# Depthwise convolution on TensorE: blocks of eight time steps by 16 channels in place of four by 32

## What was changed

A group of 32 channels is now two halves of 16 channels, each with eight time phases on the partitions and 256 columns. Each half takes five shifts, so a group is ten matmuls of 256 columns in place of nine of 512. WB grows from 36x32 to 80x16 columns, and the copies into and out of this layout are eight DMAs in place of four. The layer norm's scale and bias now differ between the halves, so its ScalarE instructions are twice as many with half the columns.

```diff
-    j = 4 * (q - 8) + k - m + 30
+    j = 8 * (q - 4) + k - m + 30
...
-                    w = WB[(4 * st + gl) % 4].rearrange("p (q m) c -> p q (m c)", m=4)
-                    for s_ in (range(5) if half == 0 else range(5, 9)):
-                        I = e.matmul(bank(b), lhsT=w[:, s_, :], rhs=UG[st % 2][:, gl, s_:s_ + 512],
-                                     start=(s_ == 0), stop=(s_ == 8))
+                    w = WB[(4 * st + gl) % 4].rearrange("p (q m) c -> p q (m c)", m=8)
+                    for s_ in range(5):
+                        I = e.matmul(bank(b)[:, half * 256:(half + 1) * 256], lhsT=w[:, 5 * half + s_, :],
+                                     rhs=UG[st % 2][:, 2 * gl + half, s_:s_ + 256], start=(s_ == 0), stop=(s_ == 4))
...
-                e.activation(out=ln_th[g % 2], in_=ln_xn[g % 2], func=AF.Tanh, bias=lnhalf[:, 16 + g:17 + g],
-                             scale=lnhalf[:, g:g + 1])
+                for z in range(2):
+                    k = 2 * g + z
+                    e.activation(out=ln_th[g % 2][:, z, :], in_=ln_xn[g % 2][:, z, :], func=AF.Tanh,
+                                 bias=lnhalf[:, 32 + k:33 + k], scale=lnhalf[:, k:k + 1])
...
-                by_phase = lambda ap: ap.rearrange("p (m n) -> p m n", m=4)
-                e.scalar_tensor_tensor(out=USt[st % 2][:, m], in0=by_phase(gluT[m % 2]), scalar=1.0,
+                by_phase = lambda ap: ap.rearrange("p (m n z) -> p z m n", m=4, z=2)
+                e.scalar_tensor_tensor(out=USt[st % 2][:, m].rearrange("p (z m) n -> p z m n", z=2),
+                                       in0=by_phase(gluT[m % 2]), scalar=1.0,
...
-                e.tensor_scalar(out=ACC[:, g, :], in0=bank(at_bank('C', g // 4, g % 4)), scalar1=convb[:, g:g + 1],
-                                scalar2=None, op0=ALU.add).then_inc(dv_conv.sem, dv_conv.up(g))
+                halves = lambda ap: ap.rearrange("p (z n) -> p z n", z=2)
+                e.tensor_tensor(out=halves(ACC[:, g, :]), in0=halves(bank(at_bank('C', g // 4, g % 4))),
+                                in1=convb[:, 2 * g:2 * g + 2].unsqueeze(2).broadcast_to([128, 2, 256]),
+                                op=ALU.add).then_inc(dv_conv.sem, dv_conv.up(g))
...
-                e.tensor_tensor(out=WB[g % 4], in0=taps[:, g, :].unsqueeze(2).broadcast_to([128, 36, 32]),
-                                in1=mask.unsqueeze(1).broadcast_to([128, 36, 32]),
+                e.tensor_tensor(out=WB[g % 4], in0=taps[:, g, :].unsqueeze(2).broadcast_to([128, 80, 16]),
+                                in1=mask.unsqueeze(1).broadcast_to([128, 80, 16]),
...
-                        for m in range(4):
-                            e.dma_start(out=UG[st % 2][m * 32:(m + 1) * 32, :, 8:520], in_=US[st % 2][:, m, :]).then_inc(
+                        for m in range(8):
+                            e.dma_start(out=UG[st % 2][m * 16:(m + 1) * 16, :, 4:260], in_=US[st % 2][:, m, :]).then_inc(
...
-                for m in range(4):
-                    e.dma_start(out=U2[:, st, m * 512:(m + 1) * 512], in_=U2s[st % 2][m * 32:(m + 1) * 32, :, :]).then_inc(
+                for m in range(8):
+                    k = m % 4 * 2 + m // 4
+                    e.dma_start(out=U2[:, st, k * 256:(k + 1) * 256], in_=U2s[st % 2][m * 16:(m + 1) * 16, :, :]).then_inc(
```

More of the change, by code:

```diff
@@ L91, in _esize @@
     return mybir.dt.size(dt)
-K_BADA, K_N1, K_N2, K_BOC, K_G, K_B31, K_CB, K_LG, K_LB = 128, 176, 184, 192, 200, 201, 205, 221, 237
-K_MASK, K_BLK, K_ALL = 253, 285, 413
+K_BADA, K_N1, K_N2, K_BOC, K_G, K_B31, K_CB, K_LG, K_LB = 128, 176, 184, 192, 200, 201, 205, 237, 269
+K_MASK, K_BLK, K_ALL = 301, 317, 445
 def _order(n):
@@ L122, in _tap_index @@
 def _tap_index():
-    k, q, m = np.meshgrid(np.arange(4), np.arange(9), np.arange(4), indexing='ij')
-    j = 4 * (q - 8) + k - m + 30
+    k, q, m = np.meshgrid(np.arange(8), np.arange(5), np.arange(8), indexing='ij')
+    j = 8 * (q - 4) + k - m + 30
     return np.where((j >= 0) & (j <= 30), j, 31)
@@ L168, in program @@
     cols_d = din("cols", [128, K_ALL])
-    wsc_d = din("taps", [128, 16 * 36])
+    wsc_d = din("taps", [128, 32 * 40])
     fg_d = din("final_g", [1, D])
@@ L270, in program @@
         boc = c_cols[:, K_BOC:K_BOC + 8]
-        convb = c_cols[:, K_CB:K_CB + 16]
-        mask = c_cols[:, K_MASK:K_MASK + 32]
+        convb = c_cols[:, K_CB:K_CB + 32]
+        mask = c_cols[:, K_MASK:K_MASK + 16]
         blk = c_cols[:, K_BLK:K_BLK + 128]
-        taps = V(alloc(16 * 36 * 4), F32, 16, 36)
+        o_THF = alloc(16 * 80 * 4)
+        taps = V(o_THF, F32, 16, 80)
         ones_f = V(alloc(512), F32, 128)
@@ L282, in program @@
         S1t, S2t = ada[:, 0:8], ada[:, 24:32]
-        lnhalf = V(alloc(128), F32, 32)
+        lnhalf = V(alloc(256), F32, 64)
         lams = V(alloc(32), F32, 8)
@@ L291, in program @@
         cbc = fgbc
-        o_THF = alloc(4096)
         THF = [V(o_THF + i * 2048, F32, 512) for i in range(2)]
@@ L307, in program @@
         o_UG = alloc(2 * 4160)
-        o_WB = alloc(4 * 2304)
+        o_WB = alloc(4 * 2560)
         o_WIN = alloc(16 * KB)
@@ L333, in program @@
         PT = [V(o_PT + i * 2048, BF16, 2, 512) for i in range(4)]
[L334 to L337, removed]
+        US = [V(o_US + i * 4096, BF16, 8, 256) for i in range(2)]
+        USt = [u.rearrange("p k (t n) -> p t k n", t=4) for u in US]
+        UG = [V(o_UG + i * 4160, BF16, 8, 260) for i in range(2)]
+        WB = [V(o_WB + i * 2560, BF16, 80, 16) for i in range(4)]
         WIN = [V(o_WIN + i * 8192, BF16, 8, 512) for i in range(2)]
@@ L352, in program @@
         U2 = V(o_PT, BF16, 4, S)
[L353 to L357, removed]
+        U2t = V(o_PT, BF16, 4, S).rearrange("p c (k t b a) -> p c t b k a", k=8, t=4, b=4)
+        U2s = [V(o_UG + i * 4096, BF16, 8, 256) for i in range(2)]
+        U2g = [U2s[i // 4][:, i % 4 * 2:i % 4 * 2 + 2, :] for i in range(8)]
+        ln_mean, ln_rstd = V(o_TMP, F32, 256), V(o_TMP + 2 * KB, F32, 256)
+        ln_xn = [V(o_TMP + (4 + 2 * i) * KB, F32, 2, 256) for i in range(2)]
         ta_ring = [V(o_TMP + i * KB, F32, 512) for i in (8, 10, 14)]
-        ln_th = [V(o_TMP + i * KB, F32, 512) for i in (12, 16)]
-        ln_zp = THF
+        ln_th = [V(o_TMP + i * KB, F32, 2, 256) for i in (12, 16)]
+        ln_zp = [V(o_THF + i * 2048, F32, 2, 256) for i in range(2)]
         gdiag = [V(o_TMP + 18 * KB + i * 512, F32, 128) for i in range(4)]
@@ L585, in _ @@
                     q.wait_ge(po_cs, po_cs.at(15))
-                    e.matmul(bank(b), lhsT=blk, rhs=cs1 if it == 3 else cs2, start=True,
+                    cs = cs1 if it == 3 else cs2
+                    e.matmul(bank(b)[:, 0:256], lhsT=blk, rhs=cs[:, 0:256], start=True, stop=False)
+                    e.matmul(bank(b)[:, 0:256], lhsT=blk, rhs=cs[:, 256:512], start=False,
                              stop=True).then_inc(pe_ln.sem, pe_ln.up(what))
@@ L755, in ln_act @@
                     q.wait_ge(dv_u2, dv_u2.at(g - 2))
-                e.activation(out=ln_th[g % 2], in_=ln_xn[g % 2], func=AF.Tanh, bias=lnhalf[:, 16 + g:17 + g],
-                             scale=lnhalf[:, g:g + 1])
-                e.activation(out=ln_zp[g % 2], in_=ln_xn[g % 2], func=AF.Identity, bias=lnhalf[:, 16 + g:17 + g],
-                             scale=lnhalf[:, g:g + 1]).then_inc(ac_ln.sem, ac_ln.up(g))
+                for z in range(2):
+                    k = 2 * g + z
+                    e.activation(out=ln_th[g % 2][:, z, :], in_=ln_xn[g % 2][:, z, :], func=AF.Tanh,
+                                 bias=lnhalf[:, 32 + k:33 + k], scale=lnhalf[:, k:k + 1])
+                for z in range(2):
+                    k = 2 * g + z
+                    I = e.activation(out=ln_zp[g % 2][:, z, :], in_=ln_xn[g % 2][:, z, :], func=AF.Identity,
+                                     bias=lnhalf[:, 32 + k:33 + k], scale=lnhalf[:, k:k + 1])
+                I.then_inc(ac_ln.sem, ac_ln.up(g))
             for it in range(32):
@@ L786, in _ @@
                 q.wait_ge(pe_gate, pe_gate.at('c', f, m))
-                e.activation(out=cvb_ring[it % 2], in_=bank(at_bank('c', f, m)), func=AF.Identity,
+                e.activation(out=cvb_ring[it % 2].rearrange("p (x a z) -> p x a z", a=16, z=2),
+                             in_=bank(at_bank('c', f, m)).rearrange("p (x z a) -> p x a z", z=2, a=16), func=AF.Identity,
                              bias=boc[:, f:f + 1], scale=1.0).then_inc(ac_gate.sem, ac_gate.up('cv', f, m))
@@ L874, in _ @@
                             op0=ALU.mult).then_inc(dv_set.sem, dv_set.up('b31'))
-            e.tensor_scalar(out=lnhalf, in0=c_cols[:, K_LG:K_LG + 32], scalar1=0.5, scalar2=None,
+            e.tensor_scalar(out=lnhalf, in0=c_cols[:, K_LG:K_LG + 64], scalar1=0.5, scalar2=None,
                             op0=ALU.mult).then_inc(dv_set.sem, dv_set.up('ln'))
@@ L1028, in ln_mu @@
                 q.wait_ge(pe_ln, pe_ln.at('sum'))
```

(26 more changed lines are left out.)

## What the kernel has to compute

```python
u_lin, u_gate = jnp.split(glu, 2, axis=-1)          # [2048, 512] each
u = u_lin * jax.nn.sigmoid(u_gate)
u = causal_depthwise_conv(u, conv_w[l], conv_b[l])  # 31 taps, each channel by itself
u = jax.nn.silu(layernorm(u, conv_ln_g[l], conv_ln_b[l]))
cv = u @ w_o_conv[l] + b_o_conv[l]
y = jax.nn.sigmoid(g_attn) * a + jax.nn.sigmoid(g_conv) * cv
```

## Where the time went without the edit

| | |
|---|---|
| median of 3 runs | 1060.88 us |
| the profiled execution: time, span | 1059.78 us, 1058.2 us |
| TensorE (PE) busy | 981.2 us, 93% |
| VectorE (DVE), ScalarE (ACT), GpSimd (POOL) busy | 584.0, 456.3, 279.6 us |
| chain that ended last: TensorE, DMA, VectorE | 81%, 6%, 4% |
| convolution matmuls (L484) on that chain | 2% |

### Profiler output for the unedited kernel

One profiled execution on the slowest core, in us unless ns is written; L12 is line 12 of the kernel. 1 busy time (PEld: TensorE's weight loads), 2 busy tenths in 40 slices (PEclk: granted clock), 3 DMA queues, 4 the chain that ended last, 5 costly groups with the idle time before them and its releaser, 6 DMA issues.

```text
span 1058.2 us, 19090 instructions; the slowest of 8 cores (1052.3 to 1058.2 us)
## 1 busy us (share of the span) xinstructions
PE 981.2 (93%) x6452; PEld 546.6 (52%) x6452; DVE 584.0 (55%) x1044; ACT 456.3 (43%) x887; POOL 279.6 (26%) x427
## 2 busy tenths in 40 slices
PE   0299998998999899999999999999999999999996
PEld 0154554555555444444444444444888444445886
DVE  5584457466455568567787744444346443343336
ACT  0582877877787456444436111111572111111221
POOL 0141526537167700011021111110333111110123
PEclk9999999999999999999999999999999999999999
DMA  9995270521162453599693398996596687780445
GB/s 297 324 228 50 32 85 12 74 41 30 33 66 34 71 65 60 83 235 240 157 199 72 33 141 132 142 141 80 78 115 139 113 107 100 99 104 8 56 56 160
DMA packets 151456, 113.56 MB, mean 107 GB/s; under 512 B 63552, under 2 KB 135488, under 8 KB 151360
## 3 DMA queue, kind: packets, MB, share of 16 engines
q0 software_dynamic: 104224, 47.19, 40.3%
q1 hardware_dynamic: 47040, 64.88, 21.9%
q10 hardware_dynamic: 96, 0.26, 0.1%
HBM read 140.62 MB, written 8.39 MB: 141 GB/s over the span
## 4 chain that ended last, share of the span: by engine, by line
PE 81%; DMA 6%; DVE 4%; issue 3%; SPq 3%; ACT 2%; POOL 0%; DVEq 0%; ACTq 0%; POOLq 0%
PE ps L645 14%; PE ps L649 14%; PE ps L662 11%; PE ps L598 5%; PE ps L469 5%; PE ps L625 5%; PE ps L476 5%; PE ps L522 5%; PE ps L552 4%; PE ps L500 3%; PE ps L424 3%; PE ps L613 3%; PE ps L578 2%; PE ps L484 2%; DMA mem<-x 2%
## 5 line engine op out<-in xcount | busy, mean ns | idle before, releaser
L645 PE MATMUL ps<-mem 128*128 128x512 bf16 x704 | 166.3, 379 | 1.7 <-DMA mem<-w_ffn_in 1.4
L649 PE MATMUL ps<-mem 128*128 128x512 bf16 x704 | 166.3, 379 | 0.0
L836 ACT ACTIVATE mem<-ps 128x512 f32<-128x512 f32 x88 | 52.5, 597 | 258.8 <-PE ps L645 252.1
L733 ACT ACTIVATE mem<-ps 128x1024 bf16<-128x1024 f32 (+1 forms) x144 | 139.5, 976 | 50.4 <-PE ps L500 32.0
L662 PE MATMUL ps<-mem 128*128 128x256 bf16 x1408 | 154.2, 273 | 3.7 <-DVE mem L1175 2.1
L662 PEld LDWEIGHTS ps<-mem 128*128 128x128 bf16 x1408 | 137.6, 98 | 20.8 <-issue 4.9
L1169 DVE SCALAR_TENSOR_TENSOR mem<-mem,ps 128x512 f32<-128x512 f32 x88 | 60.5, 687 | 135.9 <-ACT mem L836 135.8
L645 PEld LDWEIGHTS ps<-mem 128*128 128x128 bf16 x704 | 68.7, 98 | 84.8 <-issue 3.5
L649 PEld LDWEIGHTS ps<-mem 128*128 128x128 bf16 x704 | 68.9, 98 | 83.1
L522 PEld LDWEIGHTS ps<-mem 128*128 128x128 bf16 x1088 | 72.6, 98 | 44.8 <-issue 15.8
L522 PE MATMUL ps<-mem 128*128 128x129 bf16 x1088 | 85.2, 221 | 7.2 <-ACT mem L717 5.4
(11 more groups left out here) (123 smaller groups left out, 1330.7 us busy)
## 6 DMA issues: line engine op xcount, KB each, us to landing
mem<-w_ffn_in POOLq DMA_DIRECT2D x44, 512.0 KB, 9.5
mem<-x SPq DMA_DIRECT2D x32, 512.0 KB, 10.5
mem<-w_adaT SPq DMA_DIRECT2D x32, 512.0 KB, 7.1
mem<-w_adaT SPq DMA_DIRECT2D x8, 1024.0 KB, 17.1
mem<-w_in POOLq DMA_DIRECT2D x32, 256.0 KB, 9.0
out<-mem SPq DMA_DIRECT2D x62, 128.0 KB, 2.2
mem<-w_ffn_out POOLq DMA_DIRECT2D x16, 384.0 KB, 11.4
mem<-w_ffn_out POOLq DMA_DIRECT2D x16, 320.0 KB, 10.3
```

What stands on the lines that cost most here:

```text
L645: I = e.matmul(bank(ba), lhsT=w[:, kc, fi * 128:(fi + 1) * 128], rhs=H2T[:, kc, sl], start=(kc == 0), stop=(kc == 7))
L649: I = e.matmul(bank(bu), lhsT=w[:, kc, 256 + fi * 128:256 + (fi + 1) * 128], rhs=H2T[:, kc, sl], start=(kc == 0), stop=(kc == 7))
L733: e.activation(out=PT[g % 4][:, :, 0:n], in_=two_banks(g)[:, :, 0:n], func=AF.Exp, scale=0.125).then_inc(ac_p.sem, ac_p.up(g))
```

## Forecast, written ahead of the run

TensorE was taken to bound the attention stretches with convolution. Savings of 5.2 and 2.0 us, less 2.3 for third-stage copies and about 1.3 in the last stage, gave about 4 us saved: 1057.0 us, range 1052 to 1063.

## Timing with the edit

About level: a run takes 0.50% more time than it did.

The kernel became slower: 1067.81 us (median of 5 runs) against 1061.92 us (also 5 runs), ratio 1.0050 (95% interval 1.0037 to 1.0063), where about 4 us less had been forecast. Runs in which one die's cores stood at a lower granted clock, here one of 1136.00 us, are left out of every ratio. All rows are of core 5, the core of the rows ahead of the prediction, where no other core is named.

A forecast was written before the change was run, and what follows sets the result against it.

The forecast's parts named there:

- The layer norm's smaller instructions: Layer norm: the doubled, smaller ScalarE instructions were counted at nothing in the sum.
- The convolution's gain: Convolution matmuls: 5.2 us saved in the first two stages plus 2.0 us for three groups of the third.
- The copies: Copies into the convolution's layout: 2.3 us lost in the third stage, about 1.3 us net in the last.
- TensorE limits the stretches with convolution: Attention stretches with convolution: TensorE busy 15.02 of 15.20 us, ScalarE 10.47; cheaper matmuls save 0.85 us a group.
- ScalarE begins to pace the steps: First two stages: exponentials begin to pace four pairs of steps, TensorE 11.8 against ScalarE 10.5 us; 0.65 us a group kept.
- Eight issues take 4.9 us: Copies into the layout: eight issues about 4.9 us, four 2.46; third and last stages each lose up to 2.4 us.
- The 1.3 us of the last stage: Last stage's net loss: copies later by 2.4 us, first group shorter by 0.85, a slightly longer tap build.
- GpSimd's backlog eats what TensorE saves in the last stage: Last stage: GpSimd, busy 13.26 of 15.00 us, runs on with layer-norm sums to the power ScalarE awaits; TensorE's saving lost.
- The forecast's strongest way to a slower kernel: Eight copies land several us later in both late stages and doubled ScalarE instructions delay the layer norm: 1065 us.

## Afterwards

### Why the prediction was wrong

The change was forecast to save about 4 us and cost 5.3 us (ratio 1.0050, interval 1.0037 to 1.0063). The main cause is the doubled number of copies into the convolution's layout, whose issues follow one another on one queue: with eight copies put into the kernel before alone, it took 1.0051 times as long (1066.04 us), and with four of the eight left in the changed kernel, half of the convolution's input then staying at zero, it came to 0.9992 of the time before. The second cause is the layer norm's ScalarE work, cut into twice as many instructions: alone in the kernel before it cost a ratio of 1.0028. The cheaper convolution gains less than both: with both costs taken out the changed kernel took 0.9952 of the time before.

Three terms of the forecast's sum were wrong. The layer norm's smaller instructions, put at nothing, cost 4.2 us (1059.49 us with them, 1055.25 without, four copies in both). The convolution's gain, put at 7.2 us before the copies, was 4.9 us (1060.1 to 1055.25). The copies, put at 3.6 us, cost 6.2 us by the ratios (1.0050 and 0.9992). Together these differences are the 9 us between forecast and result.

- *TensorE limits the stretches with convolution, and ten matmuls of 256 columns save 0.85 us a group over nine of 512.* Right in the main for the matmuls: by line they are busy for 24.4 us in place of 36.5, or 0.76 us less a group, with the stretches of lower clock in it. At full clock five take 0.71 us with overlapping ends, about 0.55 us from first to next work, where five of 512 columns took 1.24.
- *ScalarE begins to pace the steps, so that 0.65 us a group is kept, 7.2 us before the copies.* Right in kind, but the loss was put too small. With copies and layer norm put aside, attention was 3.3 us shorter (253.9 to 250.6 us). TensorE's waits for ScalarE and VectorE in it grew from 8.3 to 14.5 us. The first stage shows it in the starts of the scores for steps 32, 40 and 56 on core 1, before and then after:

```profile
150.83 0.78 PE L500 MATMUL ps<-mem 64*128 64x256 bf16 x8
...
165.16 0.72 PE L500 MATMUL ps<-mem 64*128 64x256 bf16 x8
...
195.52 0.62 PE L500 MATMUL ps<-mem 64*128 64x256 bf16 x8
```

```profile
153.16 0.78 PE L501 MATMUL ps<-mem 64*128 64x256 bf16 x8
...
164.54 0.72 PE L501 MATMUL ps<-mem 64*128 64x256 bf16 x8
...
196.20 0.62 PE L501 MATMUL ps<-mem 64*128 64x256 bf16 x8
```

  The eight steps with convolution take 11.4 in place of 14.3 us, 2.9 us less, which is even more than was counted; by step 56 only 1.7 us of it is left (43.0 for 44.7 us from step 32). The short chunks at the start of a head, right behind the stage, are held by ScalarE and VectorE, whether TensorE comes early or not. The clock fell there as well on all eight cores of the changed kernel (0.89 on core 1 from 165 to 180 us, 1.00 before), but it is not the reason: in the changed kernel with four copies core 1 kept the full clock there and core 5 did not; step 44 came 20.2 and 21.7 us after step 32, yet step 48 came at 28.8 and 29.0 us and step 56 at 43.0 and 43.2. The price was taken from ScalarE's mean load in the stage itself and missed the steps behind it.
- *Eight issues take 4.9 us and cost up to 2.4 us more wait in each of two stages, 2.3 and about 1.3 us after what is absorbed.* The waits were foreseen almost to the tenth: 2.67 us new, and 4.86 for 2.23 us. Their price was set too low. In attention the changed kernel with eight copies takes 5.1 us more than with four (256.4 against 251.3 us), and the waits alone are that: 2.67 us, and 4.86 for the 2.29 us with four copies, 5.2 us together, with nothing absorbed. The 1.3 us of the last stage does not follow from its terms either, since 2.4 less 0.85 is 1.55 and a longer tap build adds to it. The sum also has no term for the clock. TensorE, having stood still for 4.86 us, ran its next group at the lower level: 1.23 and 1.27 us for five matmuls that take 0.72 and 0.71 at full speed, with a granted clock of 0.73 in that stretch of 8 us, where the kernel before had 1.00. But with four copies and a wait of 2.29 us six of eight cores show the same (1.23 us on core 5, at a clock of 0.53 over 7 us), so this belongs to the changed kernel and not to the doubled copies. In the kernel before, eight copies did bring a price in clock, by core: attention took 257.9 us on the core at full clock throughout and 264.2 on the core that lost most. "TensorE: Matmul & The Clock Gate" of the Trainium skill (section "HAM oscillation — how this bites in real kernels") tells of waits for a DMA after which the next matmuls start at the lower clock; the trace agrees on the cores named, and others kept 1.00 behind the same wait.
- *GpSimd's backlog eats what TensorE saves in the last stage.* Borne out. From the stage's first convolution matmul to the ScalarE instruction that waits for GpSimd's last power it was 24.5 us before (338.48 to 362.95) and 25.0 us after (340.28 to 365.31), though the matmuls had become shorter. The lower clock seems to hold about 1 us of it: in the changed kernel with four copies the same stretch was 25.4 us on core 5 (335.56 to 360.92), where the clock fell, and 24.0 us on core 1 (333.96 to 357.96), where it stayed. Even there the shorter matmuls bring only 0.5 us. A late start of this stage therefore reaches the end in full.
- *Nothing for the layer norm's smaller instructions.* This step failed outright. A layer-norm instruction of 256 columns takes 0.59 us, one of 512 0.81 us, so that a group costs ScalarE 2.2 in place of 1.6 us (34.6 and 25.8 us over 16 groups). The gates' tanh comes behind them in order: with the halves alone in the kernel before, TensorE's waits for it rose from 2.8 to 5.1 us and the gate stage from 90.7 to 93.9 us. "ScalarE: Activation LUTs" of the Trainium skill (section "Rules for kernel authors") budgets about 0.3 us an instruction plus 0.83 ns an element; the trace agrees in kind, with 0.22 us for 256 more elements and 0.37 us left over.
- The forecast's strongest way to a slower kernel named both costs, late copies and the doubled ScalarE instructions, with 1065 us, and that is what came. Slower was given a chance of 0.14, with the layer norm's part put at nothing without a look at the waits of TensorE in the gate stage, which were 2.8 us already.

With both costs taken out, the changed kernel's gate stage took 89.9 us, 0.8 us less than before, although the eight copies out of the layout stayed. The layer norm's statistics are now 256 columns wide (0.43 in place of 0.69 us for one of VectorE's instructions), which may be the reason; no run isolates it. How the 4.9 us of gain divides over attention, gates and the lower clock in the last stage is not isolated either.

### What to carry to other kernels

A new layout is priced by what feeds and drains it, not by its matmuls alone: count the issues on the queue that the next stage waits for, and the instructions that its scale and bias are cut into, at their fixed cost each (here about 0.6 us an issue and 0.37 us an instruction). An engine's mean load tells little of whether work behind it in its order is waited for; look at the waits that exist already, since those grow first. What a faster engine gains in one stretch is kept only if the next stretch is not paced by another engine, and a stall ahead of matmuls can be dearer than its length where the granted clock falls behind it.

### What was unexpected in the hardware

- The same stall had two prices. With eight copies in the kernel before, core 1 waited 3.35 us and its next five matmuls of 512 columns took 1.24 us; core 5 waited 3.36 us and they took 2.29 us, at a granted clock of 0.73 over 8 us. The attention was 258.7 and 264.2 us long, core 5 having lost the clock behind the third stage's wait as well. In the changed kernel with four copies, two cores that both waited 2.29 us took 0.71 and 1.23 us for the same five matmuls of 256 columns.
- The lower clock came with less work for TensorE. In the kernel before, six of eight cores kept the full clock throughout the attention; in the changed kernel, whose convolution matmuls are busy for 12.1 us less, it fell behind the first stage on all eight, where no copy is waited for. There it cost nothing that lasts: 1.5 us at step 44 between two cores of the run with four copies, 0.2 us at step 48.
- The copies' rows were halved with no cost that shows: four issues of half the bytes in the smaller rows left TensorE a wait of 2.29 us, four of the larger rows one of 2.23 us. The number of issues, at 0.6 us each, set the time.
